# The experts' gate and up blocks 1024 columns wide: two stages to a wave in four PSUM banks, and the scatter in two visits

### What does this kernel compute?

```python
D_MODEL, SEQ, N_EXPERTS, TOP_K, D_FF_EXPERT = 1024, 256, 8, 2, 3584

def swiglu(x, wg, wu, wd):
    return (jax.nn.silu(x @ wg) * (x @ wu)) @ wd

def moe_swiglu(x, router, wg, wu, wd):
    b, T, D = x.shape
    xt = x.reshape(b * T, D)
    logits = (xt @ router).astype(F32)
    top_v, top_i = lax.top_k(logits, TOP_K)
    wts = jax.nn.softmax(top_v, axis=-1)
    gates = jnp.sum(jax.nn.one_hot(top_i, N_EXPERTS, dtype=F32) * wts[..., None], axis=1)
    out = jnp.zeros_like(xt)
    for e in range(N_EXPERTS):
        ye = swiglu(xt, wg[e], wu[e], wd[e])
        out = out + ye * gates[:, e:e + 1].astype(xt.dtype)
    return out.reshape(b, T, D)
```

### What does the change do?

Stages go in waves: (0, 1), (2, 3), (4, 5) and (6). A wave of two stages has four gate units and then four up units; each unit holds 256 rows of 1024 columns (4 KB a row), where it held 512 rows of 512 columns. The gate and up of the wave's first stage go to banks 0 and 1, of its second to banks 2 and 3. After a wave's up units come the four down units of the wave before it; the last stage's down units follow the next item's first wave. The scatter no longer has banks 2 and 3: it uses 6 and 7 twice, two quarters after the gate units of wave 1 and two after its up units. The gather's banks are taken in another order, and the table for the scatter is turned in bank 6, within wave 2. VectorE's copy of the result stands ahead of the first stage's transposes.

```diff
@@ -50,7 +50,10 @@
 STAGES = FEXP // WIDE
 UNITS = 14
 PER_ITEM = 6 * STAGES
-ABSENT = (0, 1, 6, 7)
+ABSENT = (8, 9)
+WAVES = ((0, 1), (2, 3), (4, 5), (6,))
+WAVE_AT = (0, 10, 22, 34)
+DOWN_AT = (18, 20, 30, 32, 38, 40)
 BATCH = 4
 LATER = 2 * SEQ // (CAP + 1)
 ITEMS = NE + LATER
@@ -340,7 +343,7 @@
         esg = sb("esg", [P, MAIN])
         eh = sb("eh", [P, MAIN])
         ehT = sb("ehT", [P, 2, 4, GROUPS, GROUP])
-        GATHER = (6, 7, 2, 3)
+        GATHER = (6, 2, 7, 3)
         ye = ktab[:, K_FIRST + 2 * D:K_FIRST + 3 * D]
         NI = ITEMS + 1
         place, gatev = rt[:, 384:384 + 2 * NI], rt[:, 416:416 + 2 * NI]
@@ -437,21 +440,17 @@
         def used(group):
             return sem("used_" + group)
 
-        def gate_up_at(s, j):
-
-            return 2 + 6 * s + j
-
-        def down_at(s, j):
-
-            return 6 + 6 * s + j
-
-        def later_gate_up_at(s, j):
-
-            return 4 + j if s == 0 else 2 + 6 * s + j
-
-        def later_down_at(s, j):
-
-            return 2 + 6 * s + (4 if s < STAGES else 0) + j
+        def gate_up_at(wave, q, later=False):
+
+            return WAVE_AT[wave] + q + (2 if later and wave == 0 else 0)
+
+        def last_gate(s, later=False):
+
+            return gate_up_at(s // 2, 2 * len(WAVES[s // 2]) - 1, later)
+
+        def last_up(s, later=False):
+
+            return gate_up_at(s // 2, 4 * len(WAVES[s // 2]) - 1, later)
 
         def consumed(i, p):
 
...
@@ -571,11 +570,14 @@
                 else:
                     sp.wait_ge(sem("unit_used"), PER_ITEM * i + (p - UNITS + 1 - len(ABSENT)))
 
-            def load_gu(i, s, j, e, p):
+            def load_gu(i, wave, q, e, p):
 
                 free(i, p)
-                src = moe[("moe_w_gate", "moe_w_up")[j // 2]][0, bass.ds(e, 1), WIDE * (j % 2):WIDE * (j % 2) + WIDE, WIDE * s:WIDE * s + WIDE]
-                dst = unit[p % UNITS].rearrange("p (k n) -> p k n", k=4)
+                n = len(WAVES[wave])
+                name, part = ("moe_w_gate", "moe_w_up")[q // (2 * n)], q % (2 * n)
+                rows, c = D // (2 * n), WIDE * WAVES[wave][0]
+                src = moe[name][0, bass.ds(e, 1), rows * part:rows * part + rows, c:c + WIDE * n]
+                dst = unit[p % UNITS].rearrange("p (k n) -> p k n", n=WIDE * n)
                 sp.dma_start(dst, src.rearrange("e (k p) n -> p (e k) n", p=P)).then_inc(unit_in(p), 16)
 
             def load_d(i, p, s, j, e):
@@ -584,40 +586,37 @@
                 dst = unit[p % UNITS].rearrange("p (k n) -> p k n", k=2)
                 sp.dma_start(dst, src.rearrange("e (k p) n -> p (e k) n", p=P)).then_inc(unit_in(p), 16)
 
+            def load_down(i, p, s, e):
+                for j in range(2):
+                    load_d(i, p + j, s, j, e)
+
             def item(i, e, before=None):
                 first = before is None
-                if not first:
-                    for j in range(2):
-                        load_d(i, j, STAGES - 2, j, before)
-                for s in range(STAGES):
-                    for j in range(4):
-                        load_gu(i, s, j, e, gate_up_at(s, j))
-                    if s == 0 and not first:
-                        for j in range(2):
-                            load_d(i, down_at(0, j), STAGES - 1, j, before)
-                    if first and s == 1:
-                        for n in (1, 3):
-                            sp.wait_ge(sem("tile_ready"), NUMBER[("ho", n)] + 1)
-                    if 0 < s < STAGES - 1:
-                        for j in range(2):
-                            load_d(i, down_at(s, j), s - 1, j, e)
+                for wave, stages in enumerate(WAVES):
+                    for q in range(4 * len(stages)):
+                        if first and gate_up_at(wave, q) == UNITS - 2:
+                            for n in (1, 3):
+                                sp.wait_ge(sem("tile_ready"), NUMBER[("ho", n)] + 1)
+                        load_gu(i, wave, q, e, gate_up_at(wave, q))
+                    if wave:
+                        for s in WAVES[wave - 1]:
+                            load_down(i, DOWN_AT[s], s, e)
+                    elif not first:
+                        load_down(i, ABSENT[0], STAGES - 1, before)
 
...
@@ -995,12 +994,12 @@
             act.wait_ge(sem("logit_shift"), 1)
             a(nc.scalar.activation(rt[:, 32:48], rt[:, 16:32], ACT.Exp), sem("gate_exp"))
 
-            def silu(i, s, at=gate_up_at):
+            def silu(i, s, later=False):
                 S = STAGES * i + s
-                act.wait_ge(sem("unit_used"), consumed(i, at(s, 1)))
+                act.wait_ge(sem("unit_used"), consumed(i, last_gate(s, later)))
                 if s or not isinstance(i, int) or i:
                     act.wait_ge(sem("h_ready"), S)
-                nc.scalar.activation(esg[:], bank[0][:, 0:MAIN], ACT.Silu).then_inc(sem("sg_ready"), 1)
+                nc.scalar.activation(esg[:], bank[2 * (s % 2)][:, 0:MAIN], ACT.Silu).then_inc(sem("sg_ready"), 1)
 
             def gathered(before, width):
 
@@ -1023,14 +1022,14 @@
 
             def scatter_table(i):
                 act.wait_ge(sem("sel_turned"), i + 1)
-                nc.scalar.activation(SELT[0:CAP, :], bank[3][0:CAP, 0:SEQ], ACT.Copy).then_inc(sem("selt_ready"), 1)
-                nc.scalar.activation(gslot[0:CAP, :], bank[3][0:CAP, SEQ:SEQ + 1], ACT.Copy).then_inc(sem("selt_ready"), 1)
+                nc.scalar.activation(SELT[0:CAP, :], bank[6][0:CAP, 0:SEQ], ACT.Copy).then_inc(sem("selt_ready"), 1)
+                nc.scalar.activation(gslot[0:CAP, :], bank[6][0:CAP, SEQ:SEQ + 1], ACT.Copy).then_inc(sem("selt_ready"), 1)
 
             def item(i, first=False):
                 for s in range(STAGES):
-                    if s == 1 and not first:
-                        result(i, down_at(0, 1))
-                    if s == 4:
+                    if s == 2 and not first:
+                        result(i, ABSENT[1])
+                    if s == 5:
                         scatter_table(i)
                     silu(i, s)
 
...
@@ -1537,19 +1536,19 @@
             def over_k(a):
                 return a.rearrange("p (k e) -> p k e", k=1).to_broadcast([P, LATER, NE])
 
-            def hidden(i, s, at=gate_up_at):
+            def hidden(i, s, later=False):
                 S = STAGES * i + s
                 dve.wait_ge(sem("sg_ready"), S + 1)
-                dve.wait_ge(sem("unit_used"), consumed(i, at(s, 3)))
+                dve.wait_ge(sem("unit_used"), consumed(i, last_up(s, later)))
                 if s or not isinstance(i, int) or i:
                     dve.wait_ge(sem("ehT_ready"), 16 * S)
-                V.tensor_tensor(eh[:], esg[:], bank[1][:, 0:MAIN], ALU.mult).then_inc(sem("h_ready"), 1)
-
-            def turn_hidden(i, s, first=False, last_at=(down_at(0, 1), 1), at=down_at):
+                V.tensor_tensor(eh[:], esg[:], bank[1 + 2 * (s % 2)][:, 0:MAIN], ALU.mult).then_inc(sem("h_ready"), 1)
+
+            def turn_hidden(i, s, first=False, last_at=(ABSENT[1], -1)):
 
                 dve.wait_ge(sem("h_ready"), STAGES * i + s + 1)
                 if s >= 2:
-                    dve.wait_ge(sem("unit_used"), consumed(i, at(s - 1, 1)))
+                    dve.wait_ge(sem("unit_used"), consumed(i, DOWN_AT[s - 2] + 1))
                 elif not first:
                     dve.wait_ge(sem("unit_used"), consumed(i, last_at[s]))
                 for q in range(4):
@@ -1583,7 +1582,7 @@
 
                 dve.wait_ge(sem("comb_ready"), 4 * i - 4 + c + 1)
                 V.tensor_tensor(hT[:, 2 * c:2 * c + 2, META:T], hT[:, 2 * c:2 * c + 2, META:T],
-                                bank[GATHER[c]][:, :].rearrange("p (a b) -> p a b", a=2), ALU.add).then_inc(sem("comb_used"), 1)
+                                bank[6 + c % 2][:, :].rearrange("p (a b) -> p a b", a=2), ALU.add).then_inc(sem("comb_used"), 1)
 
             def later_table():
                 v(V.tensor_reduce(tabf[0:1, 0:1], flag[0:1, :], AX.X, ALU.add))
@@ -1607,8 +1606,9 @@
 
             def item(i, first=False, then=None, between=None):
                 for s in range(STAGES):
-                    if s == 1 and not first:
-                        result(i, down_at(0, 1))
+                    if s == 2 and not first:
+                        for c in range(2):
+                            add_result(i, c)
                     if s == 5 and then is not None:
                         dve.wait_ge(sem("sel_turned"), i + 1)
                         if then == "batch":
@@ -1617,8 +1617,10 @@
                             select(i + 1)
                             select_gates(i + 1)
                     hidden(i, s)
+                    if s == 0 and not first:
+                        result(i, ABSENT[1])
                     if s == 2 and not first:
-                        for c in range(4):
+                        for c in (2, 3):
                             add_result(i, c)
```

(187 more changed lines are left out.)

### What did one profiled run look like?

The page is one execution under the profiler, slowest core; times in us unless marked ns, Lnnn a source line. Parts: engine busy times, 40 slices in busy tenths (PEclk is TensorE's granted clock), DMA queues, the critical chain, the costliest instruction groups (busy, mean ns, idle before and its releaser), DMA issues.

```text
span 1523.8 us, 45002 instructions
## 1 busy us (share of the span) xinstructions
PE 1496.6 (98%) x19964; PEld 1214.2 (80%) x19964; DVE 717.2 (47%) x1730; ACT 310.8 (20%) x498; POOL 90.9 (6%) x93
## 2 busy tenths in 40 slices
PE   8999999999999999999999999999999999999997
PEld 6776599999988887777777777778877777777785
DVE  5478456665488854322523533432523433433433
ACT  3375344443436502000000000000000000000002
POOL 0061000000034420000000000000000000000000
PEclk9999999999999999999999999999999999999998
DMA  9322055567423444999999999999999999999991
GB/s 287 114 83 82 3 165 166 168 207 224 147 83 111 139 167 178 394 393 391 393 392 390 386 389 392 381 391 390 385 390 388 387 387 390 388 384 391 387 387 59
DMA packets 221538, 431.60 MB, mean 283 GB/s; under 512 B 9546, under 2 KB 76624, under 8 KB 221040
## 3 DMA queue, kind: packets, MB, share of 16 engines
q1 hardware_dynamic: 218104, 425.34, 76.5%
q10 hardware_dynamic: 3256, 3.54, 0.7%
HBM read 427.80 MB, written 1.05 MB: 281 GB/s over the span
## 4 chain that ended last, share of the span: by engine, by line
PE 94%; DVE 4%; ACT 1%; issue 1%; DMA 0%; ACTq 0%; DVEq 0%
PE ps L1690 92%; PE ps L1707 1%; DVE arena L1084 1%; DVE ring_lo L1291 1%; DVE arena L1225 0%; DMA ktab<-in_k_table_dram 0%; ACT ring_hi L888 0%; DVE arena L1168 0%; DVE arena L1166 0%; ACT arena L701 0%; DVE arena L1193 0%; DVE arena L1199 0%; DVE xtk_lo L1508 0%; DVE arena L1194 0%; DVE arena L1200 0%
## 5 line engine op out<-in xcount | busy, mean ns | idle before, releaser
L1690 PE MATMUL ps<-raw,xg 128*32 128x384 f32 (+2 forms) x9216 | 525.6, 379 | 0.0
L1690 PEld LDWEIGHTS ps<-raw,xg 128*32 128x32 f32 x9216 | 390.6, 110 | 115.0 <-ACT xg L1009 0.2
L1558 DVE STREAM_TRANSPOSE ehT<-eh 32x96 f32<-32x96 f32 x896 | 241.7, 270 | 62.0 <-PE ps L1690 32.1
L1690 PE MATMUL ps<-raw,ehT 128*32 128x384 f32 (+2 forms) x4608 | 267.6, 379 | 0.0
L1546 DVE TENSOR_TENSOR eh<-esg,ps 128x384 f32<-128x384 f32 x56 | 31.1, 555 | 499.1 <-PE ps L1690 480.4
L1690 PEld LDWEIGHTS ps<-raw,ehT 128*32 128x32 f32 x4608 | 202.7, 110 | 49.7 <-issue 0.2
L1003 ACT ACTIVATE esg<-ps 128x384 f32<-128x384 f32 x56 | 27.3, 488 | 672.9 <-PE ps L1690 672.9
L1690 PE MATMUL ps<-xn_hi,ring_hi 128*128 128x272 f32 x544 | 160.8, 296 | 0.9 <-DVE ring_lo L1291 0.9
L1690 PE MATMUL ps<-xn_hi,ring_lo 128*128 128x272 f32 x544 | 158.7, 292 | 0.0
L1690 PE MATMUL ps<-xn_lo,ring_hi 128*128 128x272 f32 x544 | 158.0, 290 | 0.0
L1690 PE MATMUL ps<-xn,ring 128*128 128x272 f32 (+1 forms) x640 | 156.6, 405 | 0.9 <-DVE xn L1084 0.8
(11 more groups left out here) (299 smaller groups left out, 1187.4 us busy)
## 6 DMA issues: line engine op xcount, KB each, us to landing
raw<-in_moe_w_gate_dram SPq DMA_DIRECT2D x96, 1024.0 KB, 16.0
raw<-in_moe_w_up_dram SPq DMA_DIRECT2D x96, 1024.0 KB, 15.2
raw<-in_moe_w_down_dram SPq DMA_DIRECT2D x96, 1024.0 KB, 14.0
raw_ring<-in_moe_w_down_dram SPq DMA_DIRECT2D x16, 1024.0 KB, 14.2
raw_ring<-in_moe_w_gate_dram SPq DMA_DIRECT2D x16, 1024.0 KB, 15.7
raw_ring<-in_moe_w_up_dram SPq DMA_DIRECT2D x16, 1024.0 KB, 15.6
ring<-in_w_in_ab_dram SPq DMA_DIRECT2D x12, 1024.0 KB, 6.7
ring<-in_hy_w_in_dram SPq DMA_DIRECT2D x12, 1024.0 KB, 5.0
```

The lines of the kernel that those rows point to most:

```text
L1558: V.transpose(ehT[GROUP * q:GROUP * q + GROUP, s % 2, g, :, :], src).then_inc(sem("ehT_ready"), 1)
L1690: return nc.tensor.matmul(o, l, r, start=start, stop=stop)
```

### How fast was the old version?

| what | before |
|---|---|
| time, median of 3 runs | 1525.16 us (1524.0 to 1527.57) |
| time of the profiled execution | 1525.42 us |
| its span | 1523.8 us |
| TensorE matmul (PE) busy | 1496.6 us (98%) |
| weight load (PEld) busy | 1214.2 us (80%) |
| VectorE (DVE) busy | 717.2 us (47%) |
| ScalarE (ACT) busy | 310.8 us (20%) |
| chain of work that ended last, PE | 94% |
| experts, 700 to 1400 us: DMA | 387 to 392 GB/s, DMA share 1.03 to 1.04 |
| the same: granted TensorE clock | 1.00 |

### What was expected?

The prediction took TensorE to bound the experts, with DMA nearly full but not awaited. Its terms, 4.9, about 1.7 and about 0.4 us, gave 1525.2 + 7 = about 1532 us; it forecast 1531.5 us, range 1526.0 to 1537.0.

### Faster or slower?

Run time stayed within half a per cent, up by 0.23%.

| what | before | after |
|---|---|---|
| time, median | 1525.09 us (8 runs) | 1528.41 us (8 runs, 1528.05 to 1529.91) |
| ratio, 95% interval | | 1.0023 (1.0012 to 1.0034) |
| span of the profiled execution | 1523.8 us | 1526.9 us |
| PE busy | 1496.6 us | 1497.9 us |
| DMA packets in all | 221538 | 172386 |

The change made the kernel slower by about 3.3 us. The last row of the table is the stretch from the first weight matmul in the timeline (603.54 us before, 602.68 after) to the first copy of the last result in the chain (1508.90 and 1511.85): it grew by 3.81 us. It is the steadier measure, because the experts' first weights start anywhere from 602.27 to 605.39 us in the six profiles of this study, though what TensorE does ahead of them differs at most in the order of the gather's banks. Behind the stretch the kernels take the same, 14.9 to 15.1 us to the end of the span in all six.

The account below looks back on a forecast made before the run.

Parts of the forecast that it names:

- TensorE bounds the experts, and faster loads change nothing: Experts: TensorE's chain repeats every 112.18 us without another engine; no matmul waits for the nearly full DMA, so 4 KB rows speed up nothing.
- The matmuls cost the same in any order: Experts' weight matmuls: the change keeps every matmul and removes nothing from the path; two units take 5.16 to 5.19 us.
- Each second visit costs 0.7 us, 4.9 in all: Scatter in seven items: a second visit with its own change of shape, estimated at 0.7 us, 4.9 us in all.
- The first item waits once, for 1.7 us: First item, wave 0 to wave 1: TensorE waits for a multiply and a silu over the one silu buffer, about 1.7 us.
- The gather before the fifth item costs 0.4 us more: Fifth item: the gathered tokens are now used right after the gather, which costs about 0.4 us.
- Elsewhere the later halves fit, by about 1 us in the tightest place: Wave 1: the second multiply ends about 1 us before the up units want its bank, so no wait there.
- The way to the other side: Experts: cheaper shape changes in two visits and longer runs give back some 0.6 us in eight items, about 1520 us; faster 0.08.

### Why was the prediction right, and where it was wrong?

The main cause of the slowdown is that the scatter, which adds an expert's result to its tokens, now interrupts the weight matmuls twice in each of seven items. With the second visit put alone into the kernel before, the experts' stretch, from their first weight matmul to the first copy of the last result, became 2.26 us longer; with all 16 scatter matmuls of the changed kernel put into one visit (in two banks, so that two quarters are written over: the same work, another output) it became 2.27 us shorter, of 3.81 us in all. The rest, 1.55 us, is one wait in the first item, which a second silu buffer removed. With both removed, waves, wide units and 4 KB rows took 1525.77 us, against 1525.56 for the kernel before beside it.

- *TensorE bounds the experts, and faster loads change nothing.* Right. Loads landed in 8 us instead of 14 to 16, and the end did not come sooner; SyncE only waited longer for buffers, 547 us instead of 243. That the DMA moved 389 GB/s at a share of 1.03 was no sign that it was the limit. The sign was that the chain of work that ended last stayed on TensorE from the gather to the last result, and that every item of the kernel before took the same 112.18 to 112.19 us, but for the one with the second gather.
- *The matmuls cost the same in any order.* Right. Eight units behind a visit of the scatter took 20.94 us before and after, though their order differs, and what was left of the change without its two costs was 0.01 us in 905.
- *Each second visit costs 0.7 us, 4.9 in all.* This is the term that was wrong. The direction held, and so did a cost at each visit, but its size was 0.32 to 0.33 us, 2.26 to 2.27 in all, less than half. The 0.7 was taken out of what the sum of an item left over, 0.5 to 1.1 us, and all of it was put on one visit. That sum took a pair of units at 5.16 to 5.19 us, the distance between two neighbouring starts. Over whole runs of weights (5.34, 10.54, 15.74 and 20.94 us for one to four pairs) a pair takes 5.20, and each run 0.14 once. An item of the kernel before, with 21 pairs in two runs, a visit of 2.11 us and the turn of the next scatter's table of 0.61, then comes to 109.20 + 0.28 + 2.11 + 0.61 = 112.20 us, and nothing is left over. A second visit adds one run, 0.14 us, and the first and last matmul of one more visit, which hold the engine 0.10 and 0.08 us longer than those between. That the change of shape is the cause, and not any break in a run of weights, is argued and not shown by itself. During the entry the weight loads stood still for 0.41 us, at the second visit as at the first. The Trainium skill, in "TensorEngine Tiling (Array Packing)", section Tiling Modes, under Key Properties, says that a change of the tiling mode drains the engine; the trace agrees, with these 0.41 us between weights in 128 x 32 tiles and the scatter's 96 x 128.
- *The first item waits once, for 1.7 us.* Right: the chain there went over a multiply of 0.56 us and a silu of 0.50 us, TensorE stood still for 1.34 us, and with a second silu buffer the stretch was 1.55 us shorter. The path shows it only in the first item, where no down units of an earlier item stand between the two waves.
- *The gather before the fifth item costs 0.4 us more.* That gather collects the tokens of the next four experts. The step was wrong, it cost nothing more: the piece of the chain with that gather took 118.05 us against 112.16 for the others after, and 117.73 against 111.83 before, 5.89 and 5.90 us more.
- *Elsewhere the later halves fit, by about 1 us in the tightest place.* These are the multiplies of a wave's second stage, which must end before TensorE writes their banks again. Right: no period after the first item has a link of another engine in it. In the trace of the changed kernel, the second multiply of an item's wave 0 ended 1.36 to 1.48 us before the up units of wave 1 began, in all seven items with a scatter.

The time came out 3.1 us below the 1531.5 us forecast, with a rise of 3.3 us where 6.4 was forecast. The forecast of 1531.5 itself lay 0.7 us under its sum of 1525.2 + 7, with no term for the difference. The sum of 7 us was about 3 us too high against the 3.81 us of the stretch, nearly all of it from the second visit, 2.6 us, and the gather, 0.4 us; that the time still lay inside the range is due to a range of 11 us, and not to the size of that term. The way to the other side, that two visits are cheaper and longer runs of one kind give something back, held in neither half: each second visit cost its 0.32 us, and with the longer runs alone, in one visit, the period was 112.19 us as before.

### What carries over to other kernels?

Where the chain stays on one engine and repeats to a hundredth of a microsecond, as here, suspect that engine and not the transfers, however full they look, and count how often it is made to change from one kind of work to another. Price such a change by whole runs of different length, from the first start to the start of what stands behind, and not by what is left over from a sum of short distances: here 0.04 us missing from each of 21 pairs of units, 0.8 us, made most of a leftover of 1.1. And where the effect is smaller than the spread of the runs, compare a stretch between two fixed events in the trace: here the two parts made up the whole to 0.01 us, from one trace of each kernel, where medians of a dozen runs were a microsecond off.

### What was not expected of the hardware?

- When the rows of gate and up went from 2 KB to 4 KB, the loads landed in half the time (16.0 to 8.1 us for gate), and the loads of down in the same queue, whose rows did not change, went along from 14.0 to 8.0 us. Rows and order of the units were not changed one without the other, so which of them did it is argued and not shown. The DMA engines moved 389 GB/s before and 393 GB/s after in 700 to 1400 us.
- The order of banks in the gather moved its waits (0.94 and 0.58 us idle before, 0.26 and 1.28 after) but not its length, 7.79 us from its first matmul to the first weights in both.
